# Merged recurrence products, squares added in pairs on GpSimd, and inverse levels in antiphase

**Profile.** One profiled execution on the slowest core, in us unless ns is written; L12 is line 12 of the kernel. 1 busy time (PEld: TensorE's weight loads), 2 busy tenths in 40 slices (PEclk: granted clock), 3 DMA queues, 4 the chain that ended last, 5 costly groups with the idle time before them and its releaser, 6 DMA issues. The chain is left out here.

```text
span 1905.5 us, 48562 instructions
## 1 busy us (share of the span) xinstructions
PE 1780.7 (93%) x21093; PEld 1669.7 (88%) x21093; DVE 1057.1 (55%) x2304; ACT 814.1 (43%) x1736; POOL 346.0 (18%) x258
## 2 busy tenths in 40 slices
PE   6999988878999999999999997888899999999997
PEld 5899777778989999999989986767788999999997
DVE  2433866654196483747453358575526828556563
ACT  4332654542265252434433256364325525334352
POOL 3234300021211103020223440001132030201111
PEclk8999999999999999999999999999999999999999
DMA  8763600001532323132227343000012132222311
GB/s 278 238 151 103 179 4 3 3 7 57 167 96 72 99 73 105 51 94 73 95 84 208 106 135 82 4 2 7 25 45 67 51 106 66 91 81 74 93 53 56
DMA packets 215949, 161.25 MB, mean 85 GB/s; under 512 B 21968, under 2 KB 213146, under 8 KB 215738
## 3 DMA queue, kind: packets, MB, share of 16 engines
q1 hardware_dynamic: 213818, 156.13, 27.9%
q0 software_dynamic: 1920, 2.03, 0.3%
HBM read 154.99 MB, written 3.15 MB: 83 GB/s over the span
## 5 line engine op out<-in xcount | busy, mean ns | idle before, releaser
L2374 DVE SCALAR_TENSOR_TENSOR x<-PS,mod,x 128x320 f32<-128x320 f32 (+2 forms) x240 | 90.8, 434 | 303.3 <-PE PS L982 303.3
L1017 PE MATMUL PS<-T_hi,wsplit 128*128 128x320 f32 x768 | 170.0, 309 | 0.0
L981 PE MATMUL PS<-in_hi,win 128*128 128x320 f32 x480 | 150.7, 321 | 1.6 <-ACT mix L1612 0.9
L758 POOL TENSOR_TENSOR SfR<-ring,SfR 128x768 fp32r<-128x768 f32 (+1 forms) x24 | 41.1, 1713 | 589.5 <-ACT SfR L1562 589.5
L982 PE MATMUL PS<-in_hi,win 128*128 128x320 f32 x480 | 144.9, 309 | 0.0
L981 PE MATMUL PS<-hid_hi,wsplit 128*128 128x320 f32 x440 | 133.2, 311 | 0.0
L982 PE MATMUL PS<-hid_hi,wsplit 128*128 128x320 f32 x440 | 132.5, 309 | 0.0
L1017 PEld LDWEIGHTS PS<-T_hi,wsplit 128*128 128x128 f32 x768 | 128.4, 188 | 0.0
L1017 PE MATMUL PS<-h_hi,wsplit 128*128 128x320 f32 x576 | 127.6, 309 | 0.0
L1017 PE MATMUL PS<-T_lo,wsplit 128*128 128x320 f32 x384 | 118.7, 309 | 0.0
L1756 ACT ACTIVATE mix<-PS 128x256 f32<-128x256 f32 x240 | 77.7, 388 | 93.5 <-PE PS L1338 64.6
(11 more groups left out here) (491 smaller groups left out, 5600.8 us busy)
## 6 DMA issues: line engine op xcount, KB each, us to landing
ring<-in_w_ada SPq DMA_DIRECT2D x48, 1024.0 KB, 7.5
ring<-in_ffn_w_in SPq DMA_DIRECT2D x88, 512.0 KB, 5.0
ring<-in_ffn_w_out SPq DMA_DIRECT2D x16, 768.0 KB, 4.2
ring<-in_ffn_w_out SPq DMA_DIRECT2D x16, 640.0 KB, 4.0
ring<-in_w_in SPq DMA_DIRECT2D x8, 1024.0 KB, 6.4
ring<-in_w_in SPq DMA_DIRECT2D x10, 512.0 KB, 5.6
ring<-in_w_in SPq DMA_DIRECT2D x16, 256.0 KB, 5.4
ring<-in_w_out SPq DMA_DIRECT2D x16, 256.0 KB, 6.5
```

The lines of the kernel that those rows point to most:

```text
L758: nc.gpsimd.tensor_tensor(lo, raw_w, hi, SUB).then_inc(wl_ready(), 1)
L981: mm(lat[:, 0:TH], w, v[:, 0:TH], start=(n == 0), stop=(n == total - 1))
L1017: last = mm(bank[:, 0:TH], (w_lo if p == 1 else w_hi)[:, k, :], (v_lo if p == 2 else v_hi)[:, k, :], start=(q in (A11, A12, S1_) and k == ...
L2374: last = V.scalar_tensor_tensor(x[:, m, a:b], bank[:, at:at + b - a], mod[:, gate_at + m, s:s + 1], x[:, m, a:b], MUL, ADD)
```

**Old kernel.**

| what | value |
|---|---|
| time, median of 3 runs | 1908.6 us (1905.27 to 1909.2) |
| profiled execution | 1907.33 us, span 1905.5 us |
| TensorE (PE) busy | 1780.7 us, 93% |
| weight loads (PEld) | 1669.7 us, 88% |
| VectorE (DVE) busy | 1057.1 us, 55% |
| ScalarE (ACT) busy | 814.1 us, 43% |
| GpSimd (POOL) busy | 346.0 us, 18% |
| granted TensorE clock, mean | 0.983 |

**Reference program.**

```python
def rmsnorm(x, g):
    y = x * rsqrt(mean(x * x, axis=-1) + RMS_EPS)      # over 1024 channels
    return y * g

def rwkv_scan(s0, r, w, k, v, kk, a, reverse):         # per head, state 64 x 64
    def step(S, inp):
        r_t, w_t, k_t, v_t, kk_t, a_t = inp
        S = (S * w_t[:, :, None, :]
             - einsum('bhvk,bhk->bhv', S, kk_t)[..., None] * (kk_t * a_t)[:, :, None, :]
             + v_t[..., None] * k_t[:, :, None, :])
        return S, einsum('bhvk,bhk->bhv', S, r_t)
    ...
```

**Change tried.** Token tiles hold A, two stacks of K and B (one for each chunk, so that K and B of one chunk share a tile of 128 rows) and V. The first products write A's and R's columns together. The first inverse is written straight by two products of 128 rows. Ahead of the updates' product, V is transposed twice into PSUM, the product overwrites half the rows of each, and ScalarE copies 384 columns where it copied 256. The last products contract K and V with B and the updates in one product of 128 rows, where there were two accumulating ones of 64. The levels run as two halves of two pairs. GpSimd adds the squares of blocks 0 and 1, 2 and 3, and 4 and 5, and TensorE sums the pairs; blocks 6 and 7 stay single. The norm at the very start is not touched. VectorE's and ScalarE's order of work stays.

```diff
+                def add_squares(la, which, k):
+                    e.wait_ge(sq_ready.sem, sq_ready.upto(la, which * KT + k + 1))
+                    nc.gpsimd.tensor_tensor(sq[:, 1, :], sq[:, 1, :], sq[:, 0, :], ADD).then_inc(sq_pair(), 1)
...
+                    if k in PAIR_ENDS:
+                        e.wait_ge(sq_pair.sem, sq_pair.upto(l, (0 if which else 3) + k // 2 + 1))
+                        quarters(ps[5], onesD[:, 0:32], k - 1, KT, sq[:, 1, :]).then_inc(sq_used(2), 2)
...
-                        for hd, hs, cs, os, c in tiles:
-                            mm(ps[2 * p + hd][os, 128:192], H[hs, B_ + d, c], H[hs, A_ + d, c], start=True, stop=True)
-                        for hd, hs, cs, os, c in tiles:
-                            mm(ps[2 * p + hd][cs, 0:128], H[hs, K_ + d, c], H[hs, d:d + 3:2, c], start=True, stop=True)
-                        for hd, hs, cs, os, c in tiles:
-                            last = mm(ps[2 * p + hd][cs, 192:256], H[hs, B_ + d, c], H[hs, R_ + d, c],
+                        for hd, ck, hs, cs, os, c in tiles:
+                            out = ps[2 * p + hd][os, 0:256].rearrange("p (a t) -> p a t", a=4)
+                            mm(out[:, 2:4, :] if ck else out[:, 2:0:-1, :], H[hs, B_ + d, c], H[hs, d:d + 3:2, c],
+                               start=True, stop=True)
+                        for hd, ck, hs, cs, os, c in tiles:
+                            out = ps[2 * p + hd][cs, 0:256].rearrange("p (a t) -> p a t", a=4)
+                            last = mm(out[:, 0:2 + 2 * ck:1 + 2 * ck, :], H[hs, K_ + d, c], H[hs, d:d + 3:2, c],
...
                         tr(b0[:, 256:384], H[:, A_ + d, c], ident)
                         tr(b0[:, 384:512], H[:, K_ + d, c], ident)
-                        tr(b1[:, 256:384], H[:, B_ + d, c], ident)
+                        mm(b0[64:128, 384:512], H[:, B_ + d, 128 * t:128 * t + 64], ident, start=True, stop=True)
+                        tr(b1[:, 256:384], H[:, K_ + d, c], ident)
+                        tr(b1[0:64, 256:384], H[:, B_ + d, 128 * t + 64:128 * t + 128], ident)
                         tr(b1[:, 384:512], ush[:, 4 + ht, c], ident).then_inc(tok_ps(), 1)
...
                         for hd, ck, cs, os in halves:
                             mm(ps[2 * p + 1][os, 64 * hd:64 * hd + 64], T0[p][os, hd, :], eye64[os, :],
                                start=True, stop=True)
-                            last = mm(ps[2 * p][cs, 64 * hd:64 * hd + 64], eye64[os, :], T0[p][os, hd, :],
-                                      start=True, stop=True)
+                        for ck in range(2):
+                            last = mm(ps[2 * p][rows_of[ck], 0:128], ident[:, 64 - 64 * ck:128 - 64 * ck],
+                                      T0[p].rearrange("p h t -> p (h t)"), start=True, stop=True)
...
-                        for lv in range(1, 6):
-                            at = 5 * base + (lv - 1) * ng
-                            for n, (p, ht, d, t) in enumerate(group):
-                                e.wait_ge(xy_sb.sem, xy_sb.upto(l, gx + (lv - 1) * ng + n + 1))
...
-                            for n, (p, ht, d, t) in enumerate(group):
-                                e.wait_ge(p1_sb.sem, p1_sb.upto(l, at + n + 1))
...
+                        for n in range(2):
+                            level_product(1, n)
+                        for lv in range(1, 6):
+                            for n in range(2):
+                                level_product(lv, 2 + n)
+                                level_inverse(lv, n)
+                            for n in range(2):
+                                if lv < 5:
+                                    level_product(lv + 1, n)
+                                level_inverse(lv, 2 + n)
                         for n, (p, ht, d, t) in enumerate(group):
                             e.wait_ge(xy_sb.sem, xy_sb.upto(l, gx + 5 * ng + n + 1))
+                            for ck in range(2):
+                                tr(ps[2 * p][:, 128 + 128 * ck:256 + 128 * ck], ush[:, 4 + ht, 128 * t:128 * t + 128], ident)
...
-                            for o, hd, b, r, ho in quads:
-                                mm(b[o, 128:192], TOK[p][r, tK, ho], TOK[p][r, tV, ho], start=True, stop=False)
-                            for o, hd, b, r, ho in quads:
-                                mm(b[o, 128:192], TOK[p][r, tB, ho], UG[p][r, hd, 1, :], start=False, stop=True)
-                            for o, hd, b, r, ho in quads:
-                                mm(b[o, 192:256], TOK[p][r, tV, ho], LP[p][r, hd, KR, :], start=True, stop=False,
-                            for o, hd, b, r, ho in quads:
-                                last = mm(b[o, 192:256], UG[p][r, hd, 1, :], LP[p][r, hd, BR, :], start=False,
+                            for o, hd, ck, b, os, ho in quads:
+                                mm(b[o, 128:192], TOK[p][:, tKB + ck, ho], GV[p][:, 1 + ck, hd, :],
+                            for o, hd, ck, b, os, ho in quads:
+                                last = mm(b[o, 192:256], GV[p][:, 1 + ck, hd, :], LP[p][:, hd, KBR[ck], :],
...
-                            act(UG[p].rearrange("p h a t -> p (h a t)"), ps[2 * p][:, 0:256],
+                            act(GV[p].rearrange("p a h t -> p (a h t)"), ps[2 * p][:, 0:384],
```

More of the change, by code:

```diff
@@ L107 @@
 FFN0 = UNIT_OF[("gate", 0)]
+PAIR_ENDS = (1, 3, 5)
 ROW_EARLY, ROW_LATE = (0, 1, 2, 3, 6, 7), (4, 5)
@@ L402, in build @@
         KK1 = mixv(25736 - T, T)
-        assert pb[3] + 1920 <= 25736 - T
+        assert pb[3] + 2048 <= 25736 - T
         TOK = [mix[:, b:b + 512].rearrange("p (a t) -> p a t", a=4) for b in pb]
@@ L408, in build @@
         T0 = [mix[:, b + 1408:b + 1536].rearrange("p (a t) -> p a t", a=2) for b in pb]
[L409 to L412, removed]
+        GV = [mix[:, b + 1536:b + 1920].rearrange("p (a h t) -> p a h t", a=3, h=2) for b in pb]
+        Qt = [mix[:, b + 1920:b + 2048].rearrange("p (c t) -> p c t", c=2) for b in pb]
+        tA, tKB, tV = 0, 1, 3
+        KA, BA, KBR = 0, 2, (1, 3)
         def a_and_w1(p, r, hd):
@@ L416, in a_and_w1, with b_and_br @@
             return mix[r, at:at + 1280].rearrange("p (a t) -> p a t", t=640)[:, :, 0:64]
-        def b_and_br(p, r, hd):
-            at, step = pb[p] + 256 + 64 * hd, 704 + 192 * hd
+        def b_and_br(p, r, hd, ck):
+            at = pb[p] + 128 * (tKB + ck) + 64 * hd
+            step = pb[p] + 768 + 256 * hd + 64 * KBR[ck] - at
             return mix[r, at:at + 2 * step].rearrange("p (a t) -> p a t", t=step)[:, :, 0:64]
@@ L474, in build @@
         sq_used = sig("sq_used", 2 * (KT - 1))
+        sq_pair = sig("sq_pair", 6)
         h_scaled = sig("h_scaled", 2 * KT)
@@ L836, in _ @@
                 unit_diagonals(4)
+                def add_squares(la, which, k):
+                    e.wait_ge(sq_ready.sem, sq_ready.upto(la, which * KT + k + 1))
+                    nc.gpsimd.tensor_tensor(sq[:, 1, :], sq[:, 1, :], sq[:, 0, :], ADD).then_inc(sq_pair(), 1)
                 for u in range(NPROJ, FFN0):
                     weight_low(u)
+                    k = u - NPROJ - 2
+                    if k in PAIR_ENDS:
+                        add_squares(l, 1, k)
                 e.wait_ge(fin_st.sem, fin_st.upto(l, 128))
@@ L843, in _ @@
                     weight_low(u)
+                    k = u - (NUNIT - KT) - 2
+                    if k in PAIR_ENDS:
+                        add_squares(l + 1, 0, k)
         @block.tensor
@@ L903, in norm_part, with pair_part @@
                         done(), 1)
-                def last_part(k):
[L907 to L913, removed]
+                def pair_part(which, k):
+                    if k < KT - 2 and k not in PAIR_ENDS:
+                        return
+                    la = l if which else l + 1
+                    if k in PAIR_ENDS:
+                        e.wait_ge(sq_pair.sem, sq_pair.upto(l, (0 if which else 3) + k // 2 + 1))
+                        quarters(ps[5], onesD[:, 0:32], k - 1, KT, sq[:, 1, :]).then_inc(sq_used(2), 2)
+                    else:
+                        norm_part(la, which, k)
+                def last_part(k):
+                    if k in PAIR_ENDS:
+                        e.wait_ge(sq_pair.sem, sq_pair.upto(l, 3 + k // 2 + 1))
+                    else:
+                        e.wait_ge(sq_ready.sem, sq_ready.upto(DEPTH, k + 1))
+                    if k in PAIR_ENDS or k >= KT - 2:
+                        for at, c0, step in ((0, 0, 128), (128, NL, 0)):
+                            for c in range(4):
+                                last = mm(ps[5][32 * c:32 * c + 32, at:at + 128], onesD[:, 0:32],
+                                          sq[:, k % 2, c0 + step * c:c0 + step * c + 128],
+                                          start=(k == 1 and at == 0), stop=(k == KT - 1), skip_group_check=True)
```

(68 more changed lines are left out.)

**Estimate beforehand.** The prediction took TensorE to set the pace where the change acts. It summed 1908.6 + 11 + 9 + 2 + 14 - 4, written as 1942.6, and took 1940 us, range 1916 to 1958.

**Outcome.** The kernel now needs 2.5% more time.

| what | before | after |
|---|---|---|
| time, median of 4 runs each | 1906.93 us (1904.34 to 1909.2) | 1953.74 us (1953.04 to 1954.42) |
| ratio | | 1.0246, 95% interval 1.0228 to 1.0264 |
| profiled execution, span | 1907.33 us, 1905.5 us | 1954.42 us, 1952.6 us |
| TensorE busy | 1780.7 us, 93% | 1847.9 us, 95% |
| TensorE instructions (matmuls) | 21093 | 20053 |

What follows compares the result with a forecast made beforehand.

Steps and rivals of the forecast that it cites:

- the token tiles' passes: Token tiles: four passes become seven for 40 pairs of chunks, 13.6 us, of which 11 counted beside the chain's waits.
- V's transposes: Ahead of the updates' product: two added transposes of 0.113 us for each of 40 pairs cost 9 us.
- the last products: Last products, 128 rows deep: one pass fills two quadrants instead of one, so half as many passes cost the same.
- a product costs the time it holds its quadrant, not its instruction: TensorE's 64x64 tiles side by side: cost follows quadrant time, 0.06 us per pass and quadrant, so merging saves little.
- the other way that was given a chance: Last products: passes cost by number, sixteen fewer a pair save 38 us, antiphase costs nothing; about 1889 us; faster 0.09.
- The first inverse: First inverse: its quadrant time doubles, mostly behind VectorE's waits, adding 2 us.
- Antiphase in the levels: Levels: TensorE waits 0.23 us twice a level, 18 us over 40 level steps, 14 counted.
- The squares: Sums of squares: pairs leave out twelve sets of eight passes, 6 us at most, 4 us gained after a later last square.

**Why the prediction was right in its direction and short in its size.**

The forecast was 1940 us with 1916 to 1958, slower; 1953.74 us was measured, 46.8 us more than before where 31 were forecast (1940 less 1908.6). The sum of the forecast's terms is 1940.6 and not the 1942.6 that stands in it; the 1940 taken from it is not affected.

**The main cause of the slowdown is the stacks of 128 rows.** With token tiles, products, updates' product and last products put back, and all else of the change kept, the kernel took 1905.58 us, 48 us less than with the change by the medians and 51 by the ratios to the kernel before. The forecast gave 20 us for them: 11 for the token tiles' passes, 9 for V's transposes, nothing for the last products.

**The step that failed: "a product costs the time it holds its quadrant, not its instruction".** The passes were counted rightly, and the last products do not save, though they are sixteen fewer for a pair: their stage grew by 5.1 us. So the other way that was given a chance, that passes cost by number and these save 38 us, did not come about. What the step leaves out is that TensorE also pays each time the tiling changes, between the whole 128x128 array, halves of 128x64, quadrants of 64x64 and strips of 128x32: about 0.15 us, 0.09 of it before the first pass of the new tiling and 0.05 between this pass and the next. Before, the whole recurrence of a pair ran on quadrants behind its token tiles. The change visits another tiling and comes back in the token tiles, in the first inverse, in the updates and in the last products, eight changes for each of 40 pairs. In the three stages of the stacks (token tiles, updates' product, last products) a pair now takes 0.6 + 0.5 + 0.35 us more, of which six changes are 0.9 and five more passes of 0.11 us the rest. Two runs bear it out: with the same passes in an order that leaves out 154 changes the kernel took 1940.21 us, 13.5 us less, with the three stages together 0.14 us shorter for each; and with a product of the whole array set among the transposes of the old kernel, one pass more a pair and no change of tiling, the time stayed at 1908.52 us. The price could have been read before: in the trace of the kernel before, the first quadrant product starts 0.20 us behind the last transpose, where transposes lie 0.11 us apart (the last transpose starts at 257.70 us):

```profile
257.90 0.34 PE L1257 MATMUL PS<-h 64*64 64x64 f32 x8
```

The Trainium skill, TensorEngine Tiling (Array Packing), Tiling Modes (Key Properties), has the rule: "Changing tiling mode (not just tile) drains the TensorE". The trace agrees, with 0.15 us for a change.

**The first inverse** was given 2 us, "mostly behind VectorE's waits". With its old form put back the kernel took 1945.64 us, 8 us less by the medians. The quadrant time was right, 0.2 us for a pair, but two more changes of tiling make the stage 1 us longer in each group: the last pair's inverse has no wait to hide behind and takes 0.74 us where it took 0.29.

**Antiphase in the levels** was given 14 us, 0.23 us of wait for ScalarE twice a level. The wait came as forecast: 14.7 us of idle weight loading behind ScalarE's copies, and 2.41 us from one level's copies to the next level's where the first levels of the kernel before have 2.03. It cost little: with the old order put back the kernel took 1952.94 us, within noise, and the levels 4.9 us less. In the old order TensorE's weight loading is idle for 25.1 us in "issue", with nothing in the profile to wait for, and in antiphase for 10.0. These stretches end 2.2 to 3.0 us behind the start of a packet of the instruction queue, so TensorE most likely waits for its program in them. So the mechanism was right and the net size too high, as the forecast took the old order for free of idle time.

**The squares** were given 4 us of gain. Alone they took the old kernel to 1896.84 us, 12 us less (interval 8 to 16). The twelve sets left out are worth 0.6 to 0.7 us each, changes of tiling included, 7.5 us in all, and the later last squares give back 2.2: the traces show 5.3 us for the forecast's 4. Another 3.0 us between the two traces are two stretches of the output projection in which the kernel before was granted 1.2 GHz and this one 2.4; that the squares caused this is not shown, and the rest stays open.

Together: 48 to 51 for the stacks, 6 to 8 for the first inverse, 1 to 5 for antiphase, 12 less for the squares, which is 43 to 52 us, against 46.8 measured. The forecast gave the stacks and the first inverse, whose changes of tiling it left out, 32 to 37 us too little, and antiphase and the squares together 17 to 21 too much. That the time fell within the range is in part the luck of these errors working against each other.

Two things hide part of the cost. TensorE's busy time grew by 67 us, but its idle time in "issue" fell from 28 to 8 us in the recurrence. And the clock was granted a little higher: 0.993 on average in four runs of the changed kernel, 0.986 in 26 of the kernel before. Within the runs of one kernel 0.001 of it goes with 0.9 us, over nine sets of runs, so an estimate from these is 6 us. No run tests either.

**What to carry to other kernels.**

Count changes of tiling on TensorE beside the columns: about 0.15 us each here, more than a whole pass of 128 columns. Merging products of 64 rows into one of 128 rows gained nothing here, where four quadrants already ran at once, and lost where it made a tile of another shape among them. Where several shapes are needed, do each shape for all tiles together, as far as the waits allow. Before pricing a new wait among dense small products, look how much "issue" idle time stands there already: here one took most of the other's place.

**What the runs showed of the hardware.**

- A change between tilings costs TensorE 0.15 us here. A product of 64 columns into the upper half of the output between whole transposes pays it twice (0.29 us); a transpose of 64 columns into the lower half costs nothing extra (0.16 us behind the first pass after a change, 0.11 us to the next).
- A transpose and a product of the whole array follow each other freely: 0.23 us for two product passes between transposes 0.11 us apart.
- Passes on different quadrants start out of the order of the program: in the timeline of the kernel before, a first pass of the last products (L1353) starts at 276.63 and passes of the updates' product (L1345), which stand ahead of it in the program, start at 276.73.
- In the recurrence of the kernel before TensorE is idle for 28 us with nothing in the profile to wait for. 33 of 34 such stretches end 2.2 to 3.0 us behind the start of a packet of the instruction queue; these packets start about 3.4 us apart among the dense products of the levels (264.50, 267.87, 271.30 and 274.77 us). That TensorE waits for its program there is most likely, and not tested.
